# Constant products ahead of dense work on TensorE, and one low slab on VectorE, in a two-layer hybrid diffusion backbone

## The chip, the cores and the metric

The kernel runs on one core of a Trainium2 chip. The engines are TensorE (PE in the profile; PEld is its weight load), VectorE (DVE), ScalarE (ACT), GpSimd (POOL) and SyncE (SP, which issues DMAs). Each has its own instruction stream, runs it in order, and waits for semaphores that other engines raise. The metric is the device time of one execution in microseconds (us), as the median of several runs.

## What is computed

The reference is a backbone of two layers over 512 latent tokens and 256 context tokens, of width 1024, all in float32. Each layer has a mixer and a SwiGLU feed-forward (FFN), each behind an RMS norm with a gain, scale and shift of its own:

```python
h = rms_norm(x, norm_mix[i]) * (1.0 + sc1) + sh1
x = x + g1 * mixer(h)
x = x + g2 * swiglu(rms_norm(x, norm_ffn[i]) * (1.0 + sc2) + sh2, ffn_w_in[i], ffn_w_out[i])
```

The mixer of layer 0 is gated DeltaNet (8 heads) beside Mamba-2 SSD (16 heads), scanned in both directions, with one input and one output projection; that of layer 1 is differential attention beside latent attention. Layer 0 also updates the context tokens; the output is the latent stream alone.

## The kernel before

Weights come from DRAM in slabs of 128 x 2048 floats, two buffers for each kind. For each slab ACT rounds the raw weights into a high part `Wh` (`hi_slab`, L537), and another engine subtracts that from the raw weights to get the low part `Wl`: POOL in `lo_slab` (L545, L549) or DVE in `dve_lo_slab` (L2955 to L2960). Tokens are split the same way. A product is three matmuls, high x high, low x high and high x low (`product`, L556, L568 to L570), summed in PSUM. `slab_lo` counts finished low parts; `slab_ready` (L577) makes TensorE wait for it, and SP's next load waits for it too.

The order of all work is written out by hand, one program for each engine; semaphores tie them together. For the places that the change touches:

- **Second DeltaNet group** (`pe_deltanet`, L926, with g = 1). At the end the six chunks of outputs are scaled (POOL, ACT and DVE; `dn_on`), transposed by TensorE into PSUM banks 6 and 7 in turn (`turned`, L1052), and multiplied with the gate by DVE (`gated`, L3077; `dn_og`), which frees the bank. Then all engines meet in `phase_begin`, and the SSD part begins (`pe_ssd`, L1151).
- **out0**, the output projection of layer 0. `first_mixed` (L664) does the first two of its eight slabs; a part of slab 0 runs in the pauses of SSD, and `pe_out` goes on with `first_mixed(pe, 1, 0, 8)`, the first half of slab 1.
- **FFN 0 and FFN 1**, first slab (`halves` in `pe_wide`, L585). The norm ahead of it comes in two halves of the tokens (`HALVES`). TensorE runs the first half of the tokens for both column blocks of the slab, as the normed tokens arrive (`normed_low`), and after four steps of it the part sum of the second half (`pe_part_sum`, L618: two matmuls of `ones` with the squares), from which ACT and DVE make the second half's tokens. r is 1 for FFN 0 and 3 for FFN 1; `pe_wide` gets r from `pe_ffn` (L1640) alone, as `None if grp else 2 * layer + 1`.
- **out1**, the output projection of layer 1. POOL makes the low parts of its slabs 2 to 7 and of FFN 1's first slab in one loop (`pool_stage(pool, "out1", first=1)`, L2799). On DVE, `dve_out` (L3331) adds the products to the residual.

Of the kernel before, what the change touches and what calls it, by code (L numbers as in the profile page):

```python
# [153 lines left out]
SPLIT0 = {r: sum(KD - WHOLE[x] for x in range(1, r)) for r in (1, 2, 3)}  # L154
# [116 lines left out]
def build(nc, a, out, scr):  # L271
# [3 lines left out]
    S = schedule()  # L275
# [3 lines left out]
    def sig(name):  # L279

        name = SHARED[name][0] if name in SHARED else name
        if name not in table:
            table[name] = whole.enter_context(nc.semaphore(name))
        return table[name]

    def past(name):

        return SHARED[name][1] if name in SHARED else 0
# [4 lines left out]
    with whole:  # L293

        cst = tile(whole, "cst", [C_ALL])
# [19 lines left out]
        ps = whole.enter_context(nc.psum_tensor("ps", [P, 8, 512], f32))  # L315
# [261 lines left out]
        def slab_ready(pe, n, i):  # L577
            pe.wait_ge(sig("slab_lo"), 2 * i + n + 3)

        def pe_wide(pe, name, k, hh, hl, w, ready=None, r=None):  # L580


            n0, ns, u0, c0 = S[name]

            def halves():  # L585
                slab_ready(pe, n0, 0)
                lw, ll = wide(Wh[n0 % 2], k), wide(Wl[n0 % 2], k)
                for x in range(2):
                    for cc in range(2):
                        t0, t1 = HALVES[r][x]  # L590

                        def arrived(s):
                            if cc == 0:
                                normed_low(pe, r, x, s)
                            if (x, cc, s) == (0, 0, 4):
                                pe_part_sum(pe, r, 1)
                        product(pe, cc, None if x else u0, lambda c: (lw[:, c, cc * P:(cc + 1) * P], ll[:, c, cc * P:(cc + 1) * P]),
                                lambda c, t0, t1: (hh[:, c, t0:t1], hl[:, c, t0:t1]), k, w, ready=arrived,
                                cols=((t0 // 512, t0 % 512, t0, t1),), done="gemm_done" if x else None)

            def body(i, last, slabs=(0, 1)):
                for jj in slabs:
                    n = n0 + jj
                    slot = n % 2
                    slab_ready(pe, n, i)
                    for cc in range(2):
                        lw, ll = wide(Wh[slot], k), wide(Wl[slot], k)
                        ins = product(pe, cc, 2 * i + u0 + jj,
                                      lambda c: (lw[:, c, cc * P:(cc + 1) * P], ll[:, c, cc * P:(cc + 1) * P]),
                                      lambda c, t0, t1: (hh[:, c, t0:t1], hl[:, c, t0:t1]), k, w,  # L610
                                      ready=ready if jj == 0 and cc == 0 else None)
            if r:
                halves()
                body(0, False, (1,))
            if ns > 2:
                loop(pe, ns // 2, body, 1 if r else 0)

        def pe_part_sum(pe, r, x):  # L618

            t0, t1 = HALVES[r][x]  # L620
            o = ps[:, 6 + x, 0:t1 - t0]
            if r == 2:
                pe.wait_ge(sig("ada_taken"), ADA_ROWED + 32)
            pe.wait_ge(sig("nq_add"), ADDED0[r] + ADDED[r].index((6, (x,))) + 1)
            nc.tensor.matmul(o, ones, nrs[:, t0:t1], start=True, stop=False)
            pe.wait_ge(sig("nq_sq"), SQUARED0[r] + SQUARED[r].index((7, (x,))) + 1)
            nc.tensor.matmul(o, ones, nsl[:, t0:t1], start=False, stop=True).then_inc(sig("nq_ss"), 1)
# [36 lines left out]
        def first_mixed(pe, k, s0, s1):  # L664

            n0, ns, u0, c0 = S["out0"]
            lw, ll = wide(Wh[(n0 + k) % 2], 16, P), wide(Wl[(n0 + k) % 2], 16, P)
            if s0 == 0:
                slab_ready(pe, n0 + k, 0)
                if k:  # L670
                    pe.wait_ge(sig("ss_acc"), past("ss_acc") + 20)
                else:
                    pe.wait_ge(sig("ss_ln"), past("ss_ln") + 7)
                    pe.wait_ge(sig("sd_gm"), past("sd_gm") + 24)
            product(pe, k, u0 if s0 == 0 else None, lambda c: (lw[:, c, :], ll[:, c, :]), mixed_tokens, 16, T,
                    ready=lambda s: pe.wait_ge(sig("mix_lo"), past("mix_lo") + s + 1), cols=BY_STREAM,
                    done="gemm_done" if s1 == 16 else None, span=(s0, s1))
# [248 lines left out]
        def pe_deltanet(pe, g):  # L926
# [124 lines left out]

            def turned(f):  # L1052

                pe.wait_ge(sig("dn_on"), 6 * g + f + 1)
                if f >= 2:
                    pe.wait_ge(sig("dn_og"), 6 * g + f - 1)
                for h in range(4):
                    ins = nc.tensor.transpose(ps[:, 6 + f % 2, h * P:(h + 1) * P], oacc[:, FINAL[f][0], h, :], ident)
                ins.then_inc(sig("dn_ot"), 1)
# [1697 lines left out]
        def gpsimd_program(pool):  # L2757
            pool.sem_inc(sig("slab_lo"), 2)
            nc.gpsimd.memset(ones, 1.0).then_inc(sig("ones_set"), 1)
            nc.gpsimd.memset(csil[:, :, :], 0.0)  # L2760
            nc.gpsimd.memset(epsc[:, 0:1], EPS)
            nc.gpsimd.memset(epsc[:, 1:2], P * EPS).then_inc(sig("ones_set"), 1)
            lo_slab(pool, 0, 0)
            for k in (1, 3, 5, 7):
                pool_low(pool, 0, T, k)
            lo_slab(pool, 1, 0)
            pool.wait_ge(sig("lo_even"), 4)
            pool.wait_ge(sig("lo_odd"), 4)
            for j in range(2):
                for e in (0, 514, 772):  # L2770
                    nc.gpsimd.memset(ubuf[j][:, e:e + 2], 0.0).then_inc(sig("edges"), 1)
            lo_slab(pool, 2, 0)
            pool.wait_ge(sig("slab_lo"), 21)
            with pool.Fori(9, (IN0_SLABS - 1) // 2) as i:
                for jj in range(2):
                    lo_slab(pool, jj + 1, i)
            if IN0_SLABS % 2 == 0:
                lo_slab(pool, IN0_SLABS - 1, 0)
            phase_end(pool, "pool")
            for g in range(2):  # L2780
                pool_deltanet(pool, g)
                phase_end(pool, "pool")
            phase_begin(pool, 3)
            pool_ssd(pool)
            lo_slab(pool, S["out0"][0] + 2, 0)
            pool_stage(pool, "out0", first=1)
            pool_ffn0(pool)
            nc.gpsimd.tensor_copy(ones_r[:, :], ones)
            nc.gpsimd.tensor_copy(blk_r[:, :], blk).then_inc(sig("sq_lo"), 1)
            pool_rotated(pool)  # L2790
            phase_end(pool, "pool", 9)
            pool.wait_ge(sig("at_pv"), past("at_pv") + 45)
            lo_slab(pool, S["out1"][0], 0)
            pool.wait_ge(sig("at_p"), past("at_p") + 48)
            lo_slab(pool, S["out1"][0] + 1, 0)
            phase_end(pool, "pool")
            phase_begin(pool, 13)
            lo_slab(pool, S["out1"][0] + 2, 0)
            pool_stage(pool, "out1", first=1)  # L2799
            for grp in range(3):  # L2800
                pool_stage(pool, f"fi1{grp}")
                pool_stage(pool, f"fo1{grp}", prefetch=(grp < 2))
            phase_end(pool, "pool")
# [527 lines left out]
        def dve_out(dve, name, r, layer, w):  # L3331
            n0, ns, u0, c0 = S[name]
            dve_gains(dve, r)
            for k in range(6):
                if not layer and k % 4 == 0:
                    dve.wait_ge(sig(f"x_back{k // 4}"), past(f"x_back{k // 4}") + 16)
                residual(dve, c0 + k + 1, k % 2, layer, 2, k, w, BY_STREAM if w == T else None)
                if k >= 2:
                    dve_added(dve, r, k - 1)
            for k in (6, 7):  # L3340
                residual_half(dve, r, 0, k, k % 2, layer, 2, None)
                dve_added(dve, r, k - 1, None if k == 6 else 0)

            def between(k):
                if k in (0, 4):
                    residual_half(dve, r, 1, 6 + k // 4, k // 4, layer, 2, c0 + 7 + k // 4)
                if k == 5:
                    dve_added(dve, r, 6, 1)
            dve_part(dve, r, 0, between)
            dve_part(dve, r, 1)  # L3350
# [720 lines left out]
```

## Time and profile before

| | |
|---|---|
| Runs | 2647.39, 2651.15, 2651.71 us; median 2651.15 |
| Profiled execution | 2647.99 us, of which the span from first to last instruction is 2646.2 us |
| Mean granted TensorE clock | 0.979 |
| Busy: PE, PEld, DVE, ACT, POOL | 2521.0, 2237.0, 1579.7, 1164.2, 776.8 us |
| PE instructions | 15642 |

A granted clock of 1.00 is TensorE's full 2.4 GHz, 0.50 is 1.2 GHz; a value between comes from a stretch with both. Times within the execution are us from the start of the span. TensorE's matmuls overlap at their ends, so the distance from start to start is the price of one in a stream, and the duration is longer. An idle time in square brackets is that of the engine just before the instruction, with what ended it.

### The profile page before, as it was taken

How to read it: one execution, taken by the hardware profiler on the slowest of the kernel's cores; microseconds unless marked ns; L12 is line 12 of the kernel's file. 1: busy time of each engine (PE TensorE's matmuls, PEld its weight loads, DVE VectorE, ACT ScalarE, POOL GpSimd, SP SyncE). 2: the span in 40 equal slices, each digit the busy share in tenths (PEclk: the TensorE clock that was granted, in tenths of full speed). 3: DMA queues.
4: the chain of work that ended last, by engine and by line, in shares of the span. 5: the costliest groups of instructions: out<-in, count | busy, mean ns of one | idle time of the engine just before them, and what ended most of it. 6: DMA issues, size and time to landing. Idle time of an engine off the chain costs nothing.

```text
span 2646.2 us, 41456 instructions
## 1 busy us (share of the span) xinstructions
PE 2521.0 (95%) x15642; PEld 2237.0 (85%) x15642; DVE 1579.7 (60%) x2588; ACT 1164.2 (44%) x2142; POOL 776.8 (29%) x466
## 2 busy tenths in 40 slices
PE   7999999899889899899999999999999999899999
PEld 5999999696856787899999978998788868788887
DVE  4887784978677615877766768733766661411111
ACT  4544432555578413323323346544766672322221
POOL 2000012626356332455545620000000013344443
PEclk8999999899889999999999999999999999999999
DMA  7444455021220320332443423424763302222222
GB/s 279 134 143 143 141 174 207 32 73 60 103 96 17 120 77 28 104 112 96 151 136 133 137 82 117 169 95 140 252 203 124 111 32 80 67 98 100 101 96 80
DMA packets 124354, 307.22 MB, mean 116 GB/s; under 512 B 12448, under 2 KB 38048, under 8 KB 122784
## 3 DMA queue, kind: packets, MB, share of 16 engines
q1 hardware_dynamic: 103312, 259.94, 28.8%
q10 hardware_dynamic: 20880, 45.10, 4.9%
q8 instruction: 105, 1.72, 0.3%
q14 instruction: 57, 0.47, 0.1%
HBM read 249.10 MB, written 55.84 MB: 115 GB/s over the span
## 4 chain that ended last, share of the span: by engine, by line
PE 76%; DVE 10%; ACT 5%; issue 5%; POOL 2%; DMA 1%; ACTq 0%; SPq 0%; DVEq 0%; POOLq 0%
PE ps L568 15%; PE ps L570 15%; PE ps L569 15%; PE ps L1630 3%; PE ps L1632 3%; PE ps L1631 3%; PE ps L1525 3%; PE ps L1501 2%; PE ps L1511 2%; ACT prb L2309 1%; PE ps L1405 1%; PE ps L1407 1%; PE ps L1406 1%; PE ps L897 1%; PE ps L1070 1%
## 5 line engine op out<-in xcount | busy, mean ns | idle before, releaser
L549 POOL TENSOR_TENSOR Wl<-raws,Wh 128x2048 fp32r<-128x2048 f32 (+3 forms) x82 | 318.5, 3884 | 1198.9 <-ACT Wh L543 1190.0
L568 PE MATMUL ps<-Hh,Wh 128*128 128x384 f32 (+2 forms) x1088 | 375.5, 345 | 6.5 <-DVE xT L3318 2.8
L569 PE MATMUL ps<-Hl,Wh 128*128 128x384 f32 (+2 forms) x1088 | 370.0, 340 | 0.0
L570 PE MATMUL ps<-Hh,Wl 128*128 128x384 f32 (+2 forms) x1088 | 370.0, 340 | 0.0
L543 ACT ACTIVATE Wh<-raws 128x2048 fp32r<-128x2048 f32 (+3 forms) x125 | 204.9, 1640 | 180.0 <-PE ps L570 138.8
L3307 DVE SCALAR_TENSOR_TENSOR xT<-ps,mod,xT 128x384 f32<-128x384 f32 (+3 forms) x174 | 84.5, 533 | 276.2 <-PE ps L570 276.1
L568 PEld LDWEIGHTS ps<-Hh,Wh 128*128 128x128 f32 x1088 | 205.0, 188 | 16.1 <-issue 4.9
L569 PEld LDWEIGHTS ps<-Hl,Wh 128*128 128x128 f32 x1088 | 205.0, 188 | 6.2 <-issue 1.9
L570 PEld LDWEIGHTS ps<-Hh,Wl 128*128 128x128 f32 x1088 | 205.0, 188 | 4.8
L2972 DVE SCALAR_TENSOR_TENSOR ybuf<-ubuf,vec,ybuf 128x770 f32<-128x770 f32 x144 | 155.5, 1080 | 55.0 <-ACT ybuf L1827 40.5
L568 PE MATMUL ps<-H1h,Wh 128*128 128x512 f32 (+1 forms) x368 | 142.3, 387 | 4.4 <-DVE H1l L2847 3.4
L569 PE MATMUL ps<-H1l,Wh 128*128 128x512 f32 (+1 forms) x368 | 141.0, 383 | 0.0
L570 PE MATMUL ps<-H1h,Wl 128*128 128x512 f32 (+1 forms) x368 | 140.8, 383 | 0.0
L2722 POOL TENSOR_TENSOR Wl<-raws,Wh 128x512 fp32r<-128x512 f32 x80 | 116.9, 1473 | 70.7 <-ACT Wh L2219 70.7
L3479 DVE TENSOR_TENSOR hdb<-sgb,ps 128x512 f32<-128x512 f32 x22 | 15.1, 687 | 188.1 <-PE ps L570 188.1
L568 PE MATMUL ps<-G0h,Wh 128*128 128x384 f32 (+2 forms) x352 | 119.1, 338 | 6.2 <-DVE xT L3307 3.2
L570 PE MATMUL ps<-G0h,Wl 128*128 128x384 f32 (+2 forms) x352 | 117.8, 335 | 0.0
L569 PE MATMUL ps<-G0l,Wh 128*128 128x384 f32 (+2 forms) x352 | 117.7, 334 | 0.0
L2959 DVE TENSOR_TENSOR Wl<-raws,Wh 128x2048 fp32r<-128x2048 f32 (+1 forms) x41 | 82.1, 2002 | 52.9 <-ACT Wh L543 52.8
L1630 PE MATMUL ps<-Hh,Wh 128*128 128x384 f32 x320 | 107.3, 335 | 2.1 <-issue 1.2
L1632 PE MATMUL ps<-Hh,Wl 128*128 128x384 f32 x320 | 106.9, 334 | 0.0
L1631 PE MATMUL ps<-Hl,Wh 128*128 128x384 f32 x320 | 106.9, 334 | 0.0
(501 smaller groups left out, 6721.8 us busy)
## 6 DMA issues: line engine op xcount, KB each, us to landing
raws<-in_slabs SPq DMA_DIRECT2D x218, 512.0 KB, 4.6
adl<-in_ada ACTq DMA_DIRECT2D x48, 512.0 KB, 3.7
ada<-in_ada SPq DMA_DIRECT2D x32, 512.0 KB, 3.7
raws<-in_slabs SPq DMA_DIRECT2D x62, 256.0 KB, 3.3
chunks<-obuf ACTq DMA_DIRECT2D x48, 256.0 KB, 2.1
ada<-in_ada SPq DMA_DIRECT2D x8, 1024.0 KB, 11.8
chunks<-uh SPq DMA_DIRECT2D x17, 384.0 KB, 2.4
lows<-ul SPq DMA_DIRECT2D x17, 384.0 KB, 2.6
```

The costliest lines, as they stand in the source:

```text
L543: nc.scalar.activation(Wh[n % 2][:, 0:w], raw[n % 2][:, 0:w], ACT.Copy).then_inc(sig("slab_hi"), 1)
L549: nc.gpsimd.tensor_tensor(Wl[n % 2][:, 0:w], raw[n % 2][:, 0:w], Wh[n % 2][:, 0:w].bitcast(f32), ALU.subtract).then_inc(sig("slab_lo"), 1)
L568: nc.tensor.matmul(o, lhs(c)[0], rhs(c, t0, t1)[0], start=(s == 0), stop=False)
L569: nc.tensor.matmul(o, lhs(c)[0], rhs(c, t0, t1)[1], start=False, stop=False)
L570: last = nc.tensor.matmul(o, lhs(c)[1], rhs(c, t0, t1)[0], start=False, stop=(s == k - 1))
L1630: nc.tensor.matmul(o, h[:, at], th, start=(k == 0), stop=False)
L1631: nc.tensor.matmul(o, h[:, at], tl, start=False, stop=False)
L1632: ins = nc.tensor.matmul(o, l[:, at], th, start=False, stop=(k == 3))
L2722: nc.gpsimd.tensor_tensor(by_k(piece(Wl, q)), source(n, q), by_k(piece(Wh, q)).bitcast(f32), ALU.subtract)\
L2959: nc.vector.tensor_tensor(Wl[n % 2][:, 0:w], raw[n % 2][:, 0:w], Wh[n % 2][:, 0:w].bitcast(f32), ALU.subtract).then_inc(sig("slab_lo"), 1)
L2972: nc.vector.scalar_tensor_tensor(ybuf[cc][:, 0:770], ubuf[cc][:, k:k + 770], w, ybuf[cc][:, 0:770], ALU.mult, ALU.add).then_inc(sig("conv_ ...
L3307: ins = nc.vector.scalar_tensor_tensor(x, ps[:, 2 * pair + b, at:at + t1 - t0], mod[:, ds(k + c, 1)], x, ALU.mult, ALU.add)
```

## The change

`pe_steady(pe, bank, n)` multiplies `ones` with 512 columns of the constants n times into a PSUM bank; nobody reads the result, and the next product there overwrites it. It is called at these places, each with the bank's wait where that is needed: in `halves` ahead of the wait for the slab (2 products for r = 1, 5 for r = 2) and, in front of the part sum, 5, 2 or 4 products for r = 1, 2, 3; ahead of the second half of the tokens for r = 3 (6); in `first_mixed` for slab 1 (7); and in `turned` of the second DeltaNet group for f = 2 and f = 4 (2 and 4), where the wait for the free bank now comes first. The low part of out1's slab 7 moves from POOL to DVE, between the residuals of chunks 5 and 6, and POOL's loop is written out without it.

```diff
@@ pe_wide and ahead of it
+        def pe_steady(pe, bank, n):
+            for _ in range(n):
+                nc.tensor.matmul(ps[:, bank, :], ones, cst[:, 0:512], start=True, stop=True)
...
             def halves():
+                if r == 2:
+                    pe.wait_ge(sig("lat_evac"), SPLIT0[2] + 3)
+                    pe_steady(pe, 0, 5)
+                pe.wait_ge(sig("gemm_evac0"), u0 + 1)
+                if r == 1:
+                    pe_steady(pe, 1, 2)
                 slab_ready(pe, n0, 0)
...
                         def arrived(s):
+                            if (r, x, cc, s) == (3, 1, 0, 0):
+                                pe_steady(pe, 1, 6)
                             if cc == 0:
                                 normed_low(pe, r, x, s)
                             if (x, cc, s) == (0, 0, 4):
+                                pe_steady(pe, 1, {1: 5, 2: 2, 3: 4}[r])
                                 pe_part_sum(pe, r, 1)
@@ first_mixed
                 slab_ready(pe, n0 + k, 0)
                 if k:
                     pe.wait_ge(sig("ss_acc"), past("ss_acc") + 20)
+                    pe.wait_ge(sig("gemm_evac1"), u0 + 1)
+                    pe_steady(pe, 2, 7)
@@ turned
-                pe.wait_ge(sig("dn_on"), 6 * g + f + 1)
                 if f >= 2:
                     pe.wait_ge(sig("dn_og"), 6 * g + f - 1)
+                if g and f in (2, 4):
+                    pe_steady(pe, 6, f)
+                pe.wait_ge(sig("dn_on"), 6 * g + f + 1)
@@ gpsimd_program
             lo_slab(pool, S["out1"][0] + 2, 0)
-            pool_stage(pool, "out1", first=1)
+            for n in (3, 4, 5, 6):
+                lo_slab(pool, S["out1"][0] + n, 0)
+            pool.wait_ge(sig("slab_lo"), S["out1"][0] + 10)
+            lo_slab(pool, S["out1"][0] + 8, 0)
@@ dve_out
+            if layer:
+                dve.wait_ge(sig("slab_lo"), n0 + 9)
+                dve_lo_slab(dve, n0 + 7, 0)
             for k in (6, 7):
                 residual_half(dve, r, 0, k, k % 2, layer, 2, None)
```

## Rows read from the trace of the kernel before

**Rows 1.** Page part 4: chain that ended last, shares by engine.

```profile
PE 76%; DVE 10%; ACT 5%; issue 5%; POOL 2%; DMA 1%; ACTq 0%; SPq 0%; DVEq 0%; POOLq 0%
```

**Rows 2.** Windows of PE: stretch, length, busy (count), granted clock, DMA share, GB/s.

```profile
742.50:743.00 0.50, 0.00 (x0) 0.53 0.00 0
903.00:931.00 28.00, 27.21 (x154) 1.00 0.38 137
2251.50:2254.50 3.00, 3.00 (x15) 0.50 0.56 160
2286.00:2291.50 5.50, 5.50 (x24) 0.50 0.37 145
```

**Rows 3.** Timeline of PE, out0: start, length, line, form, count [idle before, releaser].

```profile
1020.63 1.02 PE L625 MATMUL ps<-nrs,ones 128*128 128x512 f32 x2
1021.49 1.02 PE L627 MATMUL ps<-nsl,ones 128*128 128x512 f32 x2
...
1022.46 0.28 PE L569 MATMUL ps<-MlC,Wh 128*128 128x256 f32 x1
```

**Rows 4.** Timeline of PE, start of out0's dense products.

```profile
903.65 0.50 PE L568 MATMUL ps<-MhL,Wh 128*128 128x512 f32 x1 [0.51 <-DVE Wl L3239]
```

**Rows 5.** Timeline of PE, end of the second DeltaNet group.

```profile
735.84 1.04 PE L1058 MATMUL ps<-cst,dv 128*128 128x128 f32 x8
...
740.21 0.66 PE L1058 MATMUL ps<-cst,dv 128*128 128x128 f32 x4 [1.54 <-POOL dv L2632]
...
744.00 2.28 PE L1058 MATMUL ps<-cst,dv 128*128 128x128 f32 x8 [2.13 <-ACT dv L2019]
```

**Rows 6.** Timeline of DVE, the same stretch.

```profile
743.11 1.40 DVE L3081 SCALAR_TENSOR_TENSOR ktok<-ps,vec,zbuf 128x512 f32<-128x512 f32 x2
...
746.31 0.75 DVE L3081 SCALAR_TENSOR_TENSOR ktok<-ps,vec,zbuf 128x512 f32<-128x512 f32 x1 [0.43 <-PE ps L1058]
```

**Rows 7.** Timeline of ACT, the same stretch.

```profile
747.28 2.02 ACT L2071 ACTIVATE srhs<-cst,gone 128x64 f32<-128x64 f32 x8 [1.97 <-DVEq L490]
```

**Rows 8.** Chain in order of time, first SSD items: start, length, engine, line.

```profile
753.06 0.77 PE ps L1164 x2
...
769.27 0.42 PE ps L1164 x2
```

**Rows 9.** Timeline of PE, start of FFN 0.

```profile
1033.18 0.50 PE L568 MATMUL ps<-Hh,Wh 128*128 128x512 f32 x1 [1.33 <-POOL Wl L549]
...
1039.05 0.76 PE L625 MATMUL ps<-nrs,ones 128*128 128x256 f32 x2 [2.81 <-DVE nrs L3329]
```

**Rows 10.** Timeline of ACT, start of FFN 0.

```profile
1042.02 0.46 ACT L1730 ACTIVATE nrs<-ps,epsc 128x256 f32<-128x256 f32 x1
```

**Rows 11.** Timeline of DVE, start of FFN 0.

```profile
1043.01 4.48 DVE L2842 SCALAR_TENSOR_TENSOR nmd<-xT,amod,nrs 128x256 f32<-128x256 f32 x2 [1.91 <-ACT nrs L1732]
```

**Rows 12.** Timeline of PE, out1's last slab.

```profile
2251.27 0.58 PE L568 MATMUL ps<-Ah,Wh 128*128 128x256 f32 x1 [2.20 <-POOL Wl L549]
```

**Rows 13.** Timeline of POOL, out1's last slab.

```profile
2246.65 4.56 POOL L549 TENSOR_TENSOR Wl<-raws,Wh 128x2048 fp32r<-128x2048 f32 x1 [6.26 <-ACT Wh L543]
```

**Rows 14.** Instructions of line 2959, ns min/median/max.

```profile
L2959 DVE TENSOR_TENSOR Wl<-raws,Wh x41: 1217/2285/2293, 100.7 to 1892.3; 128x2048 fp32r<-128x2048 f32 x30, 128x1024 fp32r<-128x1024 f32 x11
```

**Rows 15.** Timeline of DVE, start of FFN 1.

```profile
2273.45 0.47 DVE L2847 SCALAR_TENSOR_TENSOR H1l<-nmd,mod,H1h 128x256 fp32r<-128x256 f32 x1
...
2289.67 0.48 DVE L2847 SCALAR_TENSOR_TENSOR H1l<-nmd,mod,H1h 128x256 fp32r<-128x256 f32 x1 [0.18 <-ACT H1h L1740]
```

**Rows 16.** Timeline of ACT, start of FFN 1.

```profile
2276.86 1.90 ACT L543 ACTIVATE Wh<-raws 128x2048 fp32r<-128x2048 f32 x1
```

**Rows 17.** Timeline of PE, start of FFN 1.

```profile
2284.80 0.39 PE L568 MATMUL ps<-H1h,Wh 128*128 128x256 f32 x1 [3.23 <-DVE H1l L2847]
...
2294.29 0.28 PE L570 MATMUL ps<-H1h,Wl 128*128 128x256 f32 x1
2294.41 0.40 PE L568 MATMUL ps<-H1h,Wh 128*128 128x512 f32 x1
```

## The prediction

> **What bounds the kernel now.** I read the chain of waits first: 76% of the span is TensorE, and no other engine has more than 10% [rows 1]. So what counts is TensorE's idle time and its clock. Next came the granted clock in windows. It is mostly 1.00 (2.4 GHz), and 0.50 (1.2 GHz) for a few us after some pauses. Three such stretches lie where the change works and count below: 742.5, ahead of the last transposes of DeltaNet; 2251.5 to 2254.5, out1's last slab; and 2286 to 2291.5, FFN 1's first products [rows 2]. Last, the timelines of all engines around each place, since a product put into a pause is free only if it ends before what the pause waited for.
>
> **The price of one constant product.** It multiplies `ones` with 512 fp32 columns, which is what `pe_part_sum` does for the latent half. There the two products start at 1020.63 and 1021.49, and the stream goes on at 1022.46 [rows 3]: 0.86 us each at full clock, so 1.72 at half. Each counts as two matmul records. The change issues 30 of them: 7 in out0, 6 in DeltaNet, 7 in FFN 0, 10 in FFN 1. The branches for r = 2 never run: `pe_wide` gets r only from `pe_ffn`, as 1 or 3, and the second layer's start goes through `pe_chunk`.
>
> **out0: +6.0 us.** The seven products stand behind the wait for the slab in `first_mixed(pe, 1, 0, 8)`. That wait ends at 903.65 after 0.51 us idle, and from there the products run without a pause; the clock is 1.00 over 903 to 931 already [rows 2, 4]. There is nothing to fill and nothing to warm: 7 x 0.86 = 6.0 us go straight onto the chain. Behind them queue all of out0's products, and ACT's and POOL's next slabs wait for those. I see no slack that takes them up, so 5.9 to 6.1, apart from the rival below.
>
> **DeltaNet, second group: +1.3 us.** Transposes f = 2 now come after two products. TensorE is idle for 1.54 us ahead of 740.21 [rows 5]; two products last 1.72, so they end about 0.2 us late, and DVE takes that bank only at 743.11 [rows 6]: nothing. For f = 4 the four products must first wait for `dn_og`, that is for the first of the two DVE instructions from 743.11 on, half of 1.40 us: 743.8 [rows 6]. But the pause before ended at 744.00 [rows 5]. So the products start as the pause ends and last to 743.8 + 4 x 0.86 = 747.2 at full clock. Then come eight transposes, 1.04 us at full clock against 2.28 at half [rows 5], and DVE's last take: 747.2 + 0.9 + 1.0 = 749.1, against 746.31 + 0.75 = 747.06 before [rows 6]. ACT begins the next phase 0.2 us after that [rows 7], so it begins 2.1 us late. Back comes what the SSD start gains by a clock that has not fallen: a pair of L1164 on the chain takes 0.77 us at half and 0.42 at full clock [rows 8], its transposes about as much more, and there are two such items in the slow stretch: at most 1.6 us. I take half, as there are pauses enough to lose the clock again: 2.1 - 0.8 = +1.3. The bounds: +0.5 with all of the 1.6; +4.7 if the clock falls at 742.5 as it did before [rows 2], the four products run mostly at half (up to 3.4 more) and none of their warmth is lost later.
>
> **FFN 0: 0.** Two products in a pause of 1.33 us end 0.4 us late; five in a pause of 2.81 us (4.3 us) move the part sum from 1039.05 to about 1040.8 and its end to 1041.7 [rows 9]. ACT reads that sum only at 1042.02 [rows 10], and the second half is paced by DVE, whose first pair behind that sum ends only at 1047.5 [rows 11]. The products themselves then run at full instead of half clock and have caught up. If that cover were gone it would be the 1.7 us by which the part sum is late; from -0.2 to +0.3 as it is.
>
> **out1, last slab on DVE: -3.7 us.** POOL begins the low part at 2246.65 and takes 4.56 us [rows 13]; TensorE waits 2.20 us for it, until 2251.27 [rows 12], and then has half clock over 2251.5 to 2254.5 [rows 2]. DVE does a slab of this size in 2.29 us [rows 14]. It has nothing else to do there, starts with the same release, and ends at 2248.94, while TensorE comes free at 2251.27 - 2.20 = 2249.07. What is queued behind it on DVE is the residual that needs TensorE's 2249.07; on POOL the next slab, needed 20 us later. So the 2.2 us go, and with the pause the slow clock: 3.0 us at half are 1.5 at full. Bounds: -3.9 with the restart; -2.2 if the clock falls all the same.
>
> **FFN 1: -0.85 us.** Times as before, all shifted alike by out1. Four products start after the low part of k = 4, at 2273.92 [rows 15], and end at 2277.4; the part sum ends at 2278.2, and ACT has its slab until 2278.76 anyway [rows 16]. The rest of the first half (36 products at 0.12 [rows 17]) lasts to 2282.6; six more products to 2287.7. The second half began at 2284.80 and was paced by DVE's low parts, the last of which ends at 2290.15 [rows 15, 17]. From 2287.7 eight steps of 0.36 end at 2290.6, and 24 products at 0.12 at 2293.55, against 2294.41 before [rows 17], where 2286 to 2291.5 had half clock [rows 2]. Bounds: -1.0, and +0.5 if the six end late.
>
> **The sum.** 6.0 + 1.3 + 0 - 3.7 - 0.85 = +2.75 us. The profiled execution took 2647.99 us, which gives 2650.7. The median of the runs shown, 2651.15, lies 3.2 above it, their span is 2647.39 to 2651.71; carried over to the median the forecast is 2653.9. The bounds add to +1.4 and +9.3.
>
> **The rivals.**
> Slower: the clock is already at half when the four DeltaNet products start. For it: it fell at 742.5, and the two added products fill only part of the idle time before. Against it: they do lift the share of work. It decides at 743.8. Price: +4.7 in place of +1.3, in all +6.1: 2657.3.
> Faster: out0's seven products cost nothing, because a slab or a transfer becomes the bound there and not TensorE. For it: ACT and POOL prepare each next slab just in time. Against it: both wait for TensorE's products, so they move with it. Then 2.75 - 6.0 = -3.25: 2647.9.
> Another pattern of the clock: the pauses of this execution lose it by chance, and elsewhere do not. For it: the runs differ by 4 us. Then the gains by clock (1.5 in out1, 0.85 in FFN 1, 0.8 behind DeltaNet) fall away, and +2.75 + 3.15 = +5.9 remains: 2657.0. The Trainium skill ("TensorE: Matmul & The Clock Gate", What's actually happening) says that what watches the activity is free-running and does not restart with the kernel; by that this rival would come about in some runs. This one trace can neither show nor exclude it.
>
> **How the numbers follow.** Forecast 0.55, the slow DeltaNet products 0.16, another pattern 0.11, out0 for nothing 0.10, anything else 0.08, half of it faster. 0.2% is 5.3 us, about what a measurement of this kernel tells from no change. The forecast and the fast rival lie within it, and the two slow ones just beyond it or at it. Of their 0.27 I put 0.16 beyond, with 0.04 from the rest: slower 0.20; faster 0.06; same 0.74. The range is 2648 to 2659: below, nearly to the fast rival, above to most of the bounds.
>
> **What would show it.** In the profile after: 60 new matmul records of one line; 14 of them ahead of out0's dense products, with no idle time before that they replace, and out0's end 6 us later; four products starting as DVE releases the bank ahead of f = 4, and the next phase's ACT instruction some 2 us later after them; out1's last slab without a wait of TensorE and at clock 1.00; clock 1.00 in the second half of FFN 1's first slab. I would be wrong if out0's stage is not longer, if the DeltaNet products end by the time that ACT releases f = 4, or if DVE's low part ends after TensorE has come free.

## The result: slower by 4.5 to 8.2 us of 2651, with every stage's share read from the traces

| | before | after |
|---|---|---|
| Median | 2651.31 us (20 runs, 2645.84 to 2656.61) | 2656.2 us (20 runs, 2650.28 to 2666.14) |
| Profiled execution, span | 2647.99, 2646.2 us | 2653.59, 2651.8 us |
| Mean granted clock | 0.979 | 0.984 |

The ratio is 1.0024, 95% interval 1.0017 to 1.0031: slower by 4.5 to 8.2 us. The medians differ by 4.9, the profiled spans by 5.6. The mean clock rose, and the time rose too. On the chain that ended last TensorE's share is larger than in [rows 1]:

```profile
PE 78%; DVE 10%; ACT 5%; issue 5%; POOL 1%; DMA 0%; SPq 0%; ACTq 0%; DVEq 0%; POOLq 0%
```

ACT's instructions are the same, in the same order, in all kernels of this study. So the start of the same ACT instruction, before and after, tells how late each stage is. The table gives what each stage adds against the first profile of before. Its boundaries are ACT's instructions that start at 736.04, 747.28 ([rows 7]), 905.14, 922.74, 1061.92, 2249.63, 2261.82 and 2306.24 there. It has the experiments too, since all of them are read in this way:

```
us added        to     DeltaNet  scan to  out0:   FFN 0   to      out1:   FFN 1   rest   whole
against before  736.0  736-747   905.1    -922.7  -1061.9 2249.6  -2261.8 -2306.2        span
after           1.14    4.11     -2.04    6.04    0.00    0.86    -3.72   -0.77   -0.01   5.61
e1 out0         5.93    0.00     -0.96    6.04    0.02    3.66     0.02   -0.83   -0.01  13.87
e2 DVE slab     2.44    0.00     -1.42    0.02    0.02   -0.88    -3.73   -0.78   -0.01  -4.34
e3 DeltaNet     8.19    2.43     -1.55    0.02    0.02    2.44     0.02    0.01   -0.01  11.56
e4 no out0      1.37    4.12     -1.44    0.02    0.02   -0.59    -3.71   -0.74   -0.02  -0.98
e5 FFN          2.96    0.00     -0.70    0.03    0.01    4.19    -0.12   -0.81   -0.01   5.55
e6 free bank    3.84   -0.46     -0.87    0.02    0.00   -0.37     0.02   -0.86   -0.01   1.30
e7 e2+e6+FFN 1  0.80   -0.46     -0.08    0.02    0.02   -0.76    -3.72   -0.75   -0.01  -4.96
e8 e7+scan      3.50   -0.46     -1.54    0.02    0.00   -0.16    -3.72   -0.73   -0.01  -3.09
e9 e2+e6        3.67   -0.45     -0.26    0.03   -0.03    7.14    -3.73   -0.81   -0.01   5.57
e10 two only    2.74    2.09     -0.24    0.03    0.00    0.68    -0.03   -0.04   -0.01   5.22
e11 before      3.41    0.00     -1.41    0.00    0.00   -0.99     0.03    0.04   -0.02   1.07
```

The columns of the five places with an edit (DeltaNet, out0, FFN 0, out1, FFN 1) take a few values only, while those without one ("to 736.0", "to 2249.6") run from -1 to +8 us; in the kernel before itself (e11) they are 3.41 and -0.99. With such a scatter a whole span says nothing here about an edit of 1 to 4 us.

**All products.** By the view of line 583 in the profile after: the duration is min/median/max in ns, then first and last start.

```profile
L583 PE MATMUL ps<-cst,ones x60: 590/592/1057, 739.6 to 2293.9; 128*128 128x512 f32 x60
```

These are the 60 records forecast; the maximum of 1057 ns shows that some ran at half clock.

**out0**, PE's timeline after (answers to [rows 4]):

```profile
906.88 6.28 PE L583 MATMUL ps<-cst,ones 128*128 128x512 f32 x14 [0.52 <-DVE Wl L3260]
912.59 0.80 PE L568 MATMUL ps<-MhL,Wh 128*128 128x512 f32 x1
913.22 0.39 PE L569 MATMUL ps<-MlL,Wh 128*128 128x512 f32 x1
```

The wait for the slab is as long as before (0.52 against 0.51 us) and the products stand behind it. L569 starts 6.34 us after the wait's end, against 0.34 before (903.99).

**DeltaNet**, after: PE (answers to [rows 5]), then DVE ([rows 6]), ACT ([rows 7]), and PE's windows (stretch, length, busy, granted clock, DMA share, GB/s):

```profile
739.65 1.88 PE L583 MATMUL ps<-cst,ones 128*128 128x512 f32 x4
741.37 0.64 PE L1076 MATMUL ps<-cst,dv 128*128 128x128 f32 x4
742.43 0.63 PE L1076 MATMUL ps<-cst,dv 128*128 128x128 f32 x4 [0.43 <-POOL dv L2650]
745.03 5.40 PE L583 MATMUL ps<-cst,ones 128*128 128x512 f32 x8 [1.97 <-DVE ktok L3102]
750.27 1.04 PE L1076 MATMUL ps<-cst,dv 128*128 128x128 f32 x8
```

```profile
750.91 1.41 DVE L3102 SCALAR_TENSOR_TENSOR ktok<-ps,vec,zbuf 128x512 f32<-128x512 f32 x2 [4.67 <-PE ps L1076]
```

```profile
752.53 2.02 ACT L2089 ACTIVATE srhs<-cst,gone 128x64 f32<-128x64 f32 x8 [6.10 <-DVEq L490]
```

```profile
745.03:746.20 1.17, 1.17 (x3) 1.00 0.00 0
746.20:749.60 3.40, 3.40 (x5) 0.51 0.00 0
750.27:751.30 1.03, 1.03 (x9) 1.00 0.00 0
```

The four products wait 1.97 us for DVE's release of the bank, then take 5.24 us, most of it at half clock: the pause that they were to bridge lies ahead of them, and here the clock falls all the same. DVE is idle for 4.67 us, ACT for 6.10 instead of 1.97.

**FFN 0, out1 and FFN 1**, after. FFN 0's part sum on PE and ACT's read of it (answers to [rows 9, 10]):

```profile
1050.03 0.59 PE L639 MATMUL ps<-nrs,ones 128*128 128x256 f32 x2
1051.28 0.46 ACT L1748 ACTIVATE nrs<-ps,epsc 128x256 f32<-128x256 f32 x1
```

ACT's read is 9.26 us later than before, as is all from out0's end on: FFN 0 adds nothing. The part sum, with the 9.26 taken off, begins at 1040.77, so the products make it 1.72 us late; ACT has other work until it reads the sum, and nothing is lost. DVE's low slab of out1, PE's first product of that slab, and PE's windows over the making of the slab and behind it ([rows 2, 12 to 14]):

```profile
2256.80 2.29 DVE L2980 TENSOR_TENSOR Wl<-raws,Wh 128x2048 fp32r<-128x2048 f32 x1 [1.98 <-ACT Wh L543]
2259.15 0.38 PE L568 MATMUL ps<-Ah,Wh 128*128 128x256 f32 x1
```

```profile
2256.80:2259.00 2.20, 2.20 (x20) 1.00 0.00 0
2259.00:2262.00 3.00, 3.00 (x26) 1.00 0.48 134
2291.60:2297.10 5.50, 5.50 (x31) 1.00 0.50 171
```

TensorE goes over into out1's last slab without a pause and at clock 1.00, where before it waited 2.20 us and then ran 3 us at half clock. The last row is FFN 1's second half, which had 0.50 in [rows 2]. Its last low part and the next slab's start ([rows 15, 17]):

```profile
2296.16 0.48 DVE L2868 SCALAR_TENSOR_TENSOR H1l<-nmd,mod,H1h 128x256 fp32r<-128x256 f32 x1 [0.18 <-ACT H1h L1758]
```

```profile
2300.03 0.40 PE L568 MATMUL ps<-H1h,Wh 128*128 128x512 f32 x1
```

### The profile page after: what moved, and what is told of

It reads as the page before. It is cut to its first block, busy times and chain, and to the rows that moved or that the text cites. A ratio compares the mean times of both kernels' runs of the same rounds, so it can differ in the third digit from the quotient of the medians.

```text
span 2651.8 us, 41566 instructions
## 1 busy us (share of the span) xinstructions
PE 2535.8 (96%) x15702; PEld 2239.5 (84%) x15702; DVE 1579.9 (60%) x2589; ACT 1163.4 (44%) x2142; POOL 772.3 (29%) x465
## 3 DMA queue, kind: packets, MB, share of 16 engines
q8 instruction: 105, 1.72, 0.3%
## 4 chain that ended last, share of the span: by engine, by line
PE 78%; DVE 10%; ACT 5%; issue 5%; POOL 1%; DMA 0%; SPq 0%; ACTq 0%; DVEq 0%; POOLq 0%
PE ps L568 15%; PE ps L570 15%; PE ps L569 15%; PE ps L1648 4%; PE ps L1649 3%; PE ps L1650 3%; PE ps L1543 3%; PE ps L1519 2%; PE ps L1529 2%; ACT prb L2327 1%; PE ps L1423 1%; PE ps L1425 1%; PE ps L1424 1%; PE ps L913 1%; PE ps L1088 1%
## 5 line engine op out<-in xcount | busy, mean ns | idle before, releaser
L569 PE MATMUL ps<-Hl,Wh 128*128 128x384 f32 (+2 forms) x1088 | 369.4, 340 | 0.0
L569 PEld LDWEIGHTS ps<-Hl,Wh 128*128 128x128 f32 x1088 | 204.6, 188 | 6.0 <-issue 1.9
L569 PE MATMUL ps<-H1l,Wh 128*128 128x512 f32 (+1 forms) x368 | 139.8, 380 | 0.0
L569 PE MATMUL ps<-G0l,Wh 128*128 128x384 f32 (+2 forms) x352 | 118.4, 336 | 0.0
```

The costliest lines, as they stand in the source:

```text
L569: nc.tensor.matmul(o, lhs(c)[0], rhs(c, t0, t1)[1], start=False, stop=False)
```

## The experiments

The theory: each set of products costs what of its length lies behind the last release and nothing where it ends inside a pause; out0's all lie behind it, DeltaNet's four do. The rivals: the clock, and not the length, decides; or the gains by clock come and go with the execution. Medians of before on the chips that ran these: 2650.81 (e1 to e4), 2650.91 (e5 to e8), 2651.21 (e9 to e11).

**e1: out0's seven products alone**

```diff
 pe.wait_ge(sig("ss_acc"), past("ss_acc") + 20)
+pe.wait_ge(sig("gemm_evac1"), u0 + 1)
+pe_steady(pe, 2, 7)
```

> The kernel before with the seven products ahead of out0's dense stream and nothing else. Theory (they stand behind the wait for the slab, so they are paid in full): the distance from the first product to the first matmul of the dense stream is 7 x 0.855 = 6.0 us, clock 1.00 before and after, and the whole kernel is 6.0 us slower. Rival (the later work is bound by slabs and takes them up): the products are there, but FFN 0 starts at most 1 us later. Second rival (the loss of the change comes from another pattern of the clock and not from these products): within 2 us of before.

Measured: 2659.7 us, ratio 1.003 (1.0019 to 1.0042), that is +5.0 to +11.1 us; its out0 stage adds 6.04 us, as in the kernel after. The part above 6 in the median is not of that stage. So the seven are the largest loss of the change, by themselves.

**e2: DVE's low slab alone**

```diff
-pool_stage(pool, "out1", first=1)
+for n in (3, 4, 5, 6):
+    lo_slab(pool, S["out1"][0] + n, 0)
...
+    dve_lo_slab(dve, n0 + 7, 0)
```

> The kernel before with the low part of out1's last slab on DVE instead of POOL and no constant products. Theory: TensorE's wait of 2.2 us ahead of that slab goes, and with it the half clock behind it; from chunk 5 of out1 to the next slab's first matmul 3.7 us shorter, and the kernel 3.7 us faster. Rival (only the wait goes, the clock falls there all the same): 2.2 us. Second rival (FFN 1's start then waits longer for POOL or DVE): less than 1 us in all.

Measured: 2648.43 us, ratio 0.9994 (0.9986 to 1.0003), -3.7 to +0.8 us: the whole time alone does not show a gain. The stage does, with -3.73; and FFN 1 ends 0.78 us earlier though nothing is changed there.

**e3: DeltaNet's products alone**

```diff
-pe.wait_ge(sig("dn_on"), 6 * g + f + 1)
 if f >= 2:
     pe.wait_ge(sig("dn_og"), 6 * g + f - 1)
+if g and f in (2, 4):
+    pe_steady(pe, 6, f)
+pe.wait_ge(sig("dn_on"), 6 * g + f + 1)
```

> The kernel before with the products ahead of f = 2 and f = 4 of the second DeltaNet group and nothing else. Theory (the four start only as DVE frees the bank, which is when the pause ends): the four start within 0.2 us of the end of ACT's scaling, last 3.4 us at full or up to 6.9 us at half clock, the next phase begins 2 to 5 us later, SSD gives 0.8 to 2 us of it back by a clock that has risen, and the kernel is 1 to 3 us slower. Rival (the pause covers them, the clock stays up and SSD gains): phase start within 0.5 us of before, kernel 1 to 2 us faster.

Measured: 2654.69 us, ratio 1.0011 (1.0003 to 1.002), +0.8 to +5.3 us. PE's timeline and windows in e3:

```profile
752.09 3.70 PE L583 MATMUL ps<-cst,ones 128*128 128x512 f32 x8 [1.98 <-DVE ktok L3088]
755.63 1.04 PE L1065 MATMUL ps<-cst,dv 128*128 128x128 f32 x8
```

```profile
752.09:755.63 3.54, 3.54 (x8) 1.00 0.00 0
2297.50:2303.00 5.50, 5.50 (x23) 0.50 0.36 134
```

Here the clock stayed at 1.00, the four took 3.54 us in place of 5.24, and the group's end is 2.43 us late: the same edit costs 2.4 or 4.1 us there, by the clock that it meets.

**e4: the change without out0's seven**

```diff
-pe.wait_ge(sig("gemm_evac1"), u0 + 1)
-pe_steady(pe, 2, 7)
```

> The changed kernel without the seven products of out0; all else as changed. Theory: 6.0 us less than the changed kernel, that is 1 us faster than the kernel before (-3.7 out1, -0.8 FFN 1, 0 FFN 0, +1 to +3.5 DeltaNet; between -3.5 and +0.5). Rival (out0's products keep the clock up for what follows): its dense stream shows half clock somewhere in its first 10 us, and the time is 3 us or less below that of the changed kernel.

Measured: 2649.37 us, ratio 0.9999 (0.9988 to 1.001), -3.2 to +2.7 us: no different from before. Its stages repeat those of after (4.12, -3.71, -0.74) except out0's 6.04. What is left is a loss and a gain that cancel. PE's window over the first 10 us of out0's dense products:

```profile
907.70:917.70 10.00, 9.99 (x56) 1.00 0.68 253
```

The clock is 1.00 there without the seven products, so they kept nothing up.

**e5: FFN 0 and FFN 1 alone**

```diff
+    pe.wait_ge(sig("gemm_evac0"), u0 + 1)
+    if r == 1:
+        pe_steady(pe, 1, 2)
...
+    if (r, x, cc, s) == (3, 1, 0, 0):
+        pe_steady(pe, 1, 6)
...
+    pe_steady(pe, 1, {1: 5, 3: 4}.get(r, 0))
```

> The kernel before with the products of both FFN slabs alone (FFN 0: 2 ahead of the second half and 5 ahead of the part sum; FFN 1: 4 and 6). My steps: FFN 0 costs nothing, since the part sum is late by 1 to 2 us but ACT reads it later still; FFN 1 gains 0.8 us; in all -0.8 us, within -1.5 and +0.5. Rival (the pauses of this execution lose the clock by chance): nothing gained in FFN 1, 0 to +0.5. In the trace: next slab's first product after FFN 0 at the same distance from the slab's start as before; FFN 1's second half at full clock.

Measured: 2653.16 us, ratio 1.0005 (0.9996 to 1.0014), -1.1 to +3.7 us. FFN 0 adds 0.01, FFN 1 -0.81. But e1, e2, e6 and e9 have no products in FFN 1 and show -0.78 to -0.86 as well. Windows over its second half in e9 (without products) and e5 (with them):

```profile
2291.50:2297.10 5.60, 5.36 (x24) 0.70 0.51 168
```

```profile
2291.50:2297.10 5.60, 5.60 (x32) 1.00 0.49 168
```

With clock 0.70 on the mean, the stage ends as early as with 1.00; only where the whole half has 0.50 ([rows 2], and e3's second window above) is the 0.8 us lost. All five kernels with the products (after, e4, e5, e7, e8) have 1.00 there and are 0.73 to 0.81 us shorter; of the eight profiles without them four are as short. So the products do hold the clock, but buy nothing where it does not fall for that long; that they are what saves the 0.8 us where it would is likely, and not shown.

**e6: DeltaNet's products in a bank that nobody reads, two and two**

```diff
+if g and f in (2, 4):
+    pe_steady(pe, 0, 2)
 pe.wait_ge(sig("dn_on"), 6 * g + f + 1)
```

> The kernel before with constant products in DeltaNet's second group alone, but into a bank that nobody is reading, two ahead of the transposes f = 2 and two ahead of f = 4, so that none waits for dn_og. Theory (the waiting for the bank puts the four products behind ACT's scaling, where they cost their whole length): here the products lie in the pauses, f = 4 is at most 0.3 us late, ACT's next phase starts no later than before by more than 0.3 us, and where the clock then stays up the start of the scan gains 0.8 to 2 us: -0.3 to -2 us against before, 3 to 5 us under the DeltaNet part of the change alone. Rival (any products in these pauses delay the transposes and the clock falls all the same): +1 to +3 us.

Measured: 2652.55 us, ratio 1.0004 (0.9994 to 1.0013), -1.6 to +3.4 us. PE's timeline and a window over it:

```profile
742.34 1.88 PE L583 MATMUL ps<-cst,ones 128*128 128x512 f32 x4
744.06 0.63 PE L1065 MATMUL ps<-cst,dv 128*128 128x128 f32 x4
745.03 0.66 PE L1065 MATMUL ps<-cst,dv 128*128 128x128 f32 x4 [0.34 <-POOL dv L2639]
745.53 1.88 PE L583 MATMUL ps<-cst,ones 128*128 128x512 f32 x4
747.83 0.64 PE L1065 MATMUL ps<-cst,dv 128*128 128x128 f32 x4 [0.42 <-ACT dv L2026]
748.99 0.66 PE L1065 MATMUL ps<-cst,dv 128*128 128x128 f32 x4 [0.53 <-DVE dv L3151]
```

```profile
742.34:750.00 7.66, 6.02 (x26) 1.00 0.00 0
```

The products start when TensorE comes free and end 0.42 us before ACT's release; the clock stays at 1.00; the group ends 0.46 us earlier than before, here and in e7, e8 and e9, and 2.9 to 4.6 us earlier than with the change's products. The gain hoped for at the scan's start is not seen: "scan to 905.1" is -0.08 to -1.54 in these four, and -0.70 to -1.42 in e1, e2, e5 and e11, which have no DeltaNet products.

**e7: DVE's slab, FFN 1's and the free-bank products, without out0 and FFN 0** (against the kernel before)

```diff
+    pe_steady(pe, 0, 2)
...
+    pe_steady(pe, 1, {3: 4}.get(r, 0))
...
+    dve_lo_slab(dve, n0 + 7, 0)
```

> DVE's low slab in out1, FFN 1's products and the free-bank DeltaNet products, without those in out0 and FFN 0. By addition of the parts: -3.7 (as the stage showed in the change's trace) - 0.8 - 0.3 to -2 = -4.8 to -6.5 us against before, about 2645, 10 us under the change. Rival (parts share one drift of the clock and don't add): -2 to -3 us.

Measured: 2646.86 us, ratio 0.9979 (0.9968 to 0.999), -8.5 to -2.7 us: faster than before, and by the two ratios (0.9979 and 1.0024, not run on one chip) some 0.45% faster than the change. Its stages in out1 and DeltaNet give -3.72 - 0.46 = -4.2; FFN 1's -0.75 comes on top, but half of the profiles without the products have it too.

**e8: e7 with four products in the scan's pause ahead of out0** (against e7)

```diff
+pe.wait_ge(sig("sd_gm"), past("sd_gm") + 24)
+pe.wait_ge(sig("gemm_evac0"), u0 + 1)
+pe_steady(pe, 1, 4)
 pe.wait_ge(sig("ss_ln"), past("ss_ln") + 7)
-pe.wait_ge(sig("sd_gm"), past("sd_gm") + 24)
```

> The kernel before this one (slab on DVE, FFN 1, free-bank DeltaNet) plus four constant products in the scan's pause of 3.9 us ahead of out0's first slab, behind which the clock was at half for some 7 us in the trace of before. Theory (products that end inside a pause keep the clock up and cost nothing): 4 products last 3.4 us at full clock and end before the pause's end; the first slab runs at full clock, up to 2.5 us gained, in all -6 to -9 us against before. Rival (the pause is shorter here, or the products run at half clock, 6.9 us, and end late; or the slab is paced by another engine): 0 to +3 us against the kernel without them.

Measured: 2648.43 us, ratio 0.999 (0.9982 to 0.9999), -4.8 to -0.3 us: no gain over e7. PE's timeline in e7, then in e8, and e8's windows:

```profile
884.72 0.47 PE L568 MATMUL ps<-MhL,Wh 128*128 128x512 f32 x1 [3.92 <-DVE MlC L3265]
...
887.97 0.79 PE L568 MATMUL ps<-MhL,Wh 128*128 128x512 f32 x1 [1.96 <-DVE MlC L3265]
```

```profile
882.64 3.60 PE L583 MATMUL ps<-cst,ones 128*128 128x512 f32 x8
886.75 0.47 PE L568 MATMUL ps<-MhL,Wh 128*128 128x512 f32 x1 [0.51 <-DVE MlC L3267]
...
890.00 0.80 PE L568 MATMUL ps<-MhL,Wh 128*128 128x512 f32 x1 [1.95 <-DVE MlC L3267]
```

```profile
882.64:889.80 7.16, 4.89 (x16) 1.00 0.64 201
890.00:893.30 3.30, 3.30 (x12) 0.51 0.69 221
```

The four are hidden (0.51 us of the pause are left), but the next pause of 1.95 us lies behind them, and the clock is at half after that. I expected up to 2.5 us here. Between ACT's instructions that start at 870 and 905 in before, e8 takes 0.78 us less, but so does e3 (0.77) without these products: nothing that I can put down to them.

**e9: e7 without FFN 1's products** (against e7)

```diff
-    pe_steady(pe, 1, {3: 4}.get(r, 0))
...
-    if (r, x, cc, s) == (3, 1, 0, 0):
-        pe_steady(pe, 1, 6)
```

> DVE's low slab in out1 and the free-bank DeltaNet products alone: the e7 kernel without FFN 1's products. Theory (what stages show: the slab is worth -3.7 us, the free-bank products -0.5 us up to the next phase, and FFN 1's stage ends 0.86 us earlier in every execution in which the clock does not fall for long there, with products or without): -4.2 us, within 1 us of e7, and FFN 1's stage between 0 and -0.86 us against the profile of before. Rival (FFN 1's products are worth 0.85 us of their own): its FFN 1 stage ends no earlier than in the profile of before, and -3.4 us in all.

Measured: 2646.9 us, ratio 0.9983 (0.9973 to 0.9993), -7.2 to -1.9 us, as fast as e7. FFN 1's stage is -0.81 without any product in it, so in this execution the rival's sign is missing; in e3, e10 and e11, also without products, the stage ends no earlier than in the first profile. Its span shows the scatter once more: 2651.8 us, 10.6 more than e7's, 7.9 of them between FFN 0 and out1, where neither has an edit.

**e10: the change's bank and wait, two products ahead of f = 4**

```diff
-pe.wait_ge(sig("dn_on"), 6 * g + f + 1)
 if f >= 2:
     pe.wait_ge(sig("dn_og"), 6 * g + f - 1)
+if g and f in (2, 4):
+    pe_steady(pe, 6, 2)
+pe.wait_ge(sig("dn_on"), 6 * g + f + 1)
```

> The kernel before with the change's products in DeltaNet's second group, in the change's bank and behind the wait for dn_og, but two instead of four ahead of the transposes f = 4. Theory (the products start when DVE releases the bank and their length goes on the path: +2.4 us up to ACT's next phase with four at full clock, +4.1 with four partly at half): two fewer are 1.7 us less at full clock, so +0.7 us, and up to +1.7 if the clock is at half. Rival (the wait for the bank and not the number of products costs the time): +2.4 us or more, as with four.

Measured: 2653.21 us (one run). PE's timeline and window:

```profile
746.65 2.75 PE L583 MATMUL ps<-cst,ones 128*128 128x512 f32 x4 [1.97 <-DVE ktok L3088]
749.20 1.92 PE L1065 MATMUL ps<-cst,dv 128*128 128x128 f32 x8
```

```profile
747.80:751.00 3.20, 3.20 (x10) 0.50 0.00 0
```

The stage adds 2.09 us, outside my +0.7 to +1.7. I had left out that with only two products the eight transposes can meet the half clock as well: 1.92 us for them, against 1.04 after four. The two take 2.55 us, and it is the length behind the release, with the clock that it meets, that makes the 2.1; the number of products alone does not tell it. The same two and two products in a bank that is free (e6) give -0.46: where they stand makes 2.55 us of difference.

**e11: the kernel before once more**, with no edit

> The kernel before, unchanged, profiled once more. Theory (where the clock falls in the pauses differs from execution to execution, and with it stages that no edit touches): the times up to DeltaNet's second group differ from the first profile by some us (1 to 8, as in the eight kernels with edits, all of whose edits lie behind it), out0's and out1's stages by less than 0.3 us, and FFN 1's stage by 0 or by -0.86 us. Rival (the edits themselves, by their place in the program, move those stages): it agrees with the first profile within 0.5 us everywhere.

Measured: 2649.06 us (one run). Up to 736 it is 3.41 us later than the first profile, at the scan 1.41 earlier; out0, FFN 0 and out1 agree within 0.03. FFN 1 agrees too (0.04), with the clock at half as in [rows 2]:

```profile
2287.00:2292.50 5.50, 5.50 (x23) 0.50 0.36 134
```

So this run does not show FFN 1's 0.8 coming without an edit there; e1, e2, e6 and e9 do, whose edits lie elsewhere. I had expected 0 or -0.86, and 0 decides nothing. The rest is as the theory has it.

## Why the prediction came out as it did

- **out0, +6.0:** 6.04 in both kernels that have it. The step was right, and the rival "for nothing" falls.
- **DeltaNet, +1.3:** this term was mis-sized. Start and path were right: the products begin at 745.03, which is 743.89 without the 1.14 us by which all is late up to 736; 743.8 was forecast. Two sizes were wrong. I priced the four at full clock (2.1 us late); by the rows the group's end was 4.11 and 4.12 us late with the clock at half, and 2.43 with it at full. The rival "half clock" had the place right and the size too high (up to 3.4 more; measured 1.7). And the 0.8 us that I gave back comes without the products as well. The two slow items that I counted on lie between ACT's instructions that start at 747.28 and 765.18 in the first profile: this stretch is 0.84, 1.34 and 1.34 us shorter with the change's products (after, e3, e4), and 0.84, 1.34, 0.85 and 1.33 shorter in e1, e2, e5 and e11, which have none; e6 to e10, with two and two, lie between 0.11 and 1.31. The first profile of before was slow there. (The recorded bound of +4.7 is 1.3 + 3.4, so it keeps the 0.8; with none of the warmth lost, as its words have it, its terms give 2.1 + 3.4 - 1.6 = +3.9.)
- **FFN 0, 0:** measured 0.00 to 0.02 in the three kernels with the products. The part sum was late by the 1.7 us forecast, and ACT's later read of it was cover enough.
- **out1, -3.7:** -3.71 to -3.73 in six kernels. Both parts of it, the wait and the slow restart, are as worked out.
- **FFN 1, -0.85:** the size came out (-0.77 in this stage), in part by luck. The steps ran as forecast, but four kernels without those products show the same gain, and three without them (e3, e10, e11) do not. Here the rival of "another pattern of the clock" is right in half of the cases: the first profile lost the clock there for the whole half, and not every execution does. For out1 this rival is wrong: all six kernels with the slab on DVE have the gain, and no profile without it does.
- **The sum, +2.75:** the profile's +5.61 is 6.04 + 4.11 - 2.04 - 3.72 - 0.77 = +3.62 in the stages with edits and the scan behind them, and 1.14 + 0.86 of scatter where nothing was changed. Against a mean execution of before, I take out0 6.0, DeltaNet 3.55 (the mean of 4.11, 2.43 and 4.12), out1 -3.7 and half of FFN 1's 0.8 (four of the eight profiles without its products have it): 6.0 + 3.55 - 3.7 - 0.4 = +5.4, an estimate within the interval of 4.5 to 8.2.
- **The median:** I carried the sum over by the 3.2 us at which the profiled execution lay under the median. That is the scatter ahead of DeltaNet: of the twelve later profiles eleven are 1.1 to 8.2 us later there, and one 0.8. The median after, 2656.2, lies 2.3 us above the forecast and within its range. The change itself was forecast too small: +2.75 lies under the measured 4.5 to 8.2, by DeltaNet's products above all, and the wide range took that up. In shares it is 0.17% to 0.31%, on both sides of the 0.2% by which the forecast told slower from the same.

By the rows, the same four products take 3.54 us in e3 and 5.24 us after, and the unchanged kernel's scan differs by 1.41 us between two profiles. The Trainium skill ("TensorE: Matmul & The Clock Gate", What's actually happening) says that the number of slow matmuls at a start differs from run to run of one kernel; these rows agree in kind, and show it in the middle of one.

## What to carry to other kernels

In these runs a constant product was free in two cases: where it started when TensorE came free and ended before the release that TensorE waited for (DeltaNet in e6 to e9), or where what it delayed was needed only later (FFN 0's part sum, 1.7 us late). Behind a wait on the path, for a slab or for a bank that another engine still read, its length went onto the path: 6.0 us in out0, and in DeltaNet four products of 3.5 or 5.2 us made the group 2.4 or 4.1 us late, as they came behind the pause that they were to bridge. A gain by clock that one profile promises should be looked for in a second profile of the unchanged kernel first, and an edit of a few us measured between the starts of the same instruction of an untouched engine, stage by stage, since the spans of e7 and e9 differ by 10.6 us with the same time in the median.

## What the runs showed of the hardware

The clock was at half behind a pause of 1.95 us in e8, although the products had kept TensorE busy through the pause before, and soon after one of 1.97 us in the kernel after; in e3 it was at 1.00 behind a pause of 1.98 us at the same place. What decides between the two was not settled here. And half clock is not always a loss: FFN 1's second half ended equally early at 0.70 and at 1.00. In e9 its steps at half clock start 0.79 to 0.80 us apart, and so do DVE's low parts: DVE set the pace, not the clock.
